# The down projection of an FFN as seven block products, with weight blocks combined ahead of time and kept in DRAM

**Profile.** One profiled execution on the slowest core, in us unless ns is written; L12 is line 12 of the kernel. 1 busy time (PEld: TensorE's weight loads), 2 busy tenths in 40 slices (PEclk: granted clock), 3 DMA queues, 4 the chain that ended last, 5 costly groups with the idle time before them and its releaser, 6 DMA issues. The chain is left out here.

```text
span 3100.5 us, 47313 instructions
## 1 busy us (share of the span) xinstructions
PE 2941.4 (95%) x17916; PEld 2656.7 (86%) x17916; DVE 1519.6 (49%) x2776; ACT 1094.4 (35%) x2284; POOL 903.7 (29%) x1170
## 2 busy tenths in 40 slices
PE   8999799979899999999989997999799999999998
PEld 7777689868899999988878886888679999998887
DVE  3222188875645555533332211888566555554333
ACT  4222277752422222311133222777233222222112
POOL 1000098844344445200000000332344444441000
PEclk9999899989999999999999998999899999999999
DMA  4799577744452222342126985876432222216222
GB/s 150 174 220 245 157 267 254 246 141 123 157 169 65 85 65 78 135 149 79 47 82 190 250 208 169 289 251 221 134 104 72 65 86 65 86 51 222 80 74 87
DMA packets 477553, 448.93 MB, mean 145 GB/s; under 512 B 42080, under 2 KB 400512, under 8 KB 473104
## 3 DMA queue, kind: packets, MB, share of 16 engines
q1 hardware_dynamic: 477328, 445.90, 47.3%
HBM read 293.76 MB, written 165.81 MB: 148 GB/s over the span
## 5 line engine op out<-in xcount | busy, mean ns | idle before, releaser
L212 PE MATMUL ffn_bank<-ffn_x,ffn_w 128*128 128x320 f32 (+1 forms) x2464 | 736.4, 299 | 20.3 <-DVE ffn_p L2034 6.2
L213 PE MATMUL ffn_bank<-ffn_x,ffn_w 128*128 128x320 f32 (+1 forms) x2464 | 734.0, 298 | 0.0
L214 PE MATMUL ffn_bank<-ffn_x,ffn_w 128*128 128x320 f32 (+1 forms) x2464 | 733.8, 298 | 0.0
L212 PEld LDWEIGHTS ffn_bank<-ffn_x,ffn_w 128*128 128x128 f32 x2464 | 472.2, 192 | 23.4 <-issue 14.2
L213 PEld LDWEIGHTS ffn_bank<-ffn_x,ffn_w 128*128 128x128 f32 x2464 | 472.2, 192 | 0.1
L214 PEld LDWEIGHTS ffn_bank<-ffn_x,ffn_w 128*128 128x128 f32 x2464 | 472.2, 192 | 0.0
L213 PE MATMUL ffn_bank<-ffn_wd,ffn_hid 128*128 128x512 f32 x792 | 308.1, 389 | 0.0
L212 PE MATMUL ffn_bank<-ffn_wd,ffn_hid 128*128 128x512 f32 x792 | 308.1, 389 | 0.0
L214 PE MATMUL ffn_bank<-ffn_wd,ffn_hid 128*128 128x512 f32 x792 | 308.1, 389 | 0.0
L2059 DVE TENSOR_TENSOR ffn_hid<-ffn_hraw,ffn_hid 128x768 fp32r<-128x768 f32 (+1 forms) x72 | 64.3, 893 | 322.9 <-ACT ffn_hid L1873 322.9
L1873 ACT ACTIVATE ffn_hid<-ffn_hraw 128x768 fp32r<-128x768 f32 (+1 forms) x72 | 57.0, 791 | 406.1 <-PE ffn_bank L214 392.7
(11 more groups left out here) (263 smaller groups left out, 6269.8 us busy)
## 6 DMA issues: line engine op xcount, KB each, us to landing
ffn_raw<-in_w_gate_up SPq DMA_DIRECT2D x88, 512.0 KB, 5.3
ffn_draw<-in_w_down SPq DMA_DIRECT2D x44, 512.0 KB, 4.8
ffn_ar<-attn_turned SPq DMA_DIRECT2D x36, 512.0 KB, 5.3
fox_ks<-k_split SPq DMA_DIRECT2D x16, 1088.0 KB, 5.0
band_ks<-k_split SPq DMA_DIRECT2D x16, 1088.0 KB, 5.0
hidden<-ffn_s SPq DMA_DIRECT2D x44, 288.0 KB, 2.1
hidden<-ffn_u SPq DMA_DIRECT2D x44, 288.0 KB, 2.3
ffn_hraw<-hidden SPq DMA_DIRECT2D x32, 384.0 KB, 4.6
```

The lines of the kernel that those rows point to most:

```text
L212: pe.matmul(out, xh, wh, start=first, stop=False)
L213: pe.matmul(out, xh, wl, start=False, stop=False)
L214: return pe.matmul(out, xl, wh, start=False, stop=last)
```

**Timings so far.**

| | us |
|---|---|
| Median of 3 runs (lowest, highest) | 3096.85 (3095.39, 3099.46) |
| Span of the profiled execution | 3100.5 |
| PE, share of the span with a matmul under way | 2941.4 (95%) |
| DVE / ACT / Pool busy | 1519.6 / 1094.4 / 903.7 |
| Matmuls in the two down stages | 2376 of 512 columns |
| Matmuls in the two gate and up stages | 7392 of 256 or 320 columns |

**Reference program.**

```
def swiglu(x, w_gate_up, w_down):
    gate, up = jnp.split(x @ w_gate_up, 2, axis=-1)
    return (jax.nn.silu(gate) * up) @ w_down
...
        h = h + swiglu(rms_norm(h, g_ffn[l]), w_gate_up[l], w_down[l])
    y_prompt = rms_norm(h, g_final)
```

**Change tried.** The residual columns and the features are each cut in two: inputs X11, X12 (first and second 11 feature slices of the upper four row tiles), X21, X22 (lower four), weights B11 to B22 (11 slices by 512 columns). The prompt's 8 row tiles times the weights are then seven products of sums of blocks instead of eight products of blocks (`DOWN` = 1, 2, 7, 6, 4, 5, 3). The streams' tile can take no part in the sums; it rides along as a fifth tile where a product's weight block is a plain one or stands in for one (`WITH_STREAMS`: products 1, 2, 5 and 3).

- **Weights.** In rounds 2 to 12 of gate and up SP loads the four blocks of one slice (`load_parts`, 4 x 256 KB), Pool makes four sums of 128x512 in place (`weight_sums`, at events 4, 5, 7 and 8), and SP stores them in a new DRAM tensor `down_sums` (`store_sums`). SP waits there for Pool's last sum, and ahead of the next `load_parts` for the stores.
- **Steps.** The down stage is 77 steps. A step is one feature slice of one product: one weight block of 128x512 (`load_down`, 8 buffers), one block of hidden features of 128x512 (640 with the streams; 4 buffers). ACT splits the weights of step x+2 and the hidden block of step x, DVE makes the low parts in the same order. A load goes out when the step eight earlier is done.
- **Hidden features** stay in SBUF for the whole stage, over the spent x blocks of gate and up. DVE makes their sums there in place (`third_x`, `second_x`, `first_x`, `fourth_x`, 44 operations of 128x512).
- **PSUM.** Four tiles of a product add up in four banks over 11 steps, so the bank changes after each tile, every three matmuls. Products 2, 6, 5 and 3 add on top of an earlier product in the same banks; ACT copies the earlier product to SBUF first (`keep_product`, 12 copies), and DVE adds it to or takes it from the residual rows (20 adds of 128x512). `block_out` and `streams_out` (19 of 128x512) bring the results from PSUM to `h`.
- **End.** The lower four tiles are finished with product 5, the upper four and the streams with product 3; the final norm follows this order (`LOWER + UPPER + (NT - 1,)`).

```diff
+    FC = FT // 2
+    DOWN = (1, 2, 7, 6, 4, 5, 3)
+    STEPS = len(DOWN) * FC
+    WITH_STREAMS = (1, 2, 5, 3)
+    UPPER, LOWER = (0, 1, 4, 5), (2, 3, 6, 7)
+    WS, XS = 8, 4
+    G1, G2 = (6, 7, 0, 2), (1, 3, 5, 4)
...
+                def load_down(s):
+                    if s >= WS:
+                        sp.wait_ge(down_done, step_done(s - WS))
+                    sp.dma_start(weight_source(s), weight_block(s)).then_inc(dw_in[s % WS], 16)
...
+                    if 0 <= f - FIRST_SUM < FC:
+                        store_sums(f - FIRST_SUM)
                     sp.wait_ge(hid1_done, 2 * f + 2)
                     sp.dma_start(hid_d[f, :, 1, :], u3[f % 2][:]).then_inc(hid1_stored[f % 2], 16)
+                    if 0 <= f + 1 - FIRST_SUM < FC:
+                        load_parts(f + 1 - FIRST_SUM)
...
+                        for x in range(4):
+                            load_down(x)
...
+                        for g in range(NB):
+                            sp.wait_ge(prod, products(FT - 1, g, 0))
+                            load_hidden(g)
...
+                load_down(4)
+                for i in range(2):
+                    sp.wait_ge(hid0_stored[i], 16 * (FT // 2))
+                    sp.wait_ge(hid1_stored[i], 16 * (FT // 2))
+                load_down(5)
                 sp.wait_ge(prod, 2 * NB * FT)
...
+                later = {WS + 2 * g: (load_hidden, 8 + g) for g in range(4)}
+                later.update({WS + 7 + j: (load_back, UPPER[j]) for j in range(4)})
+                later.update({WS + 11 + f: (load_lower, f) for f in range(FT)})
+                later.update({WS + 33 + j: (load_back, LOWER[j]) for j in range(4)})
...
+                def weight_sums(c, i):
...
+                    if i == 0:
+                        pool.wait_ge(t_in, 64 * (c + 1))
+                    else:
+                        pool.wait_ge(t_made, 4 * c + i)
+                    pool.tensor_tensor(out=out, in0=in0, in1=in1, op=op).then_inc(t_made, 1)
...
+                def hidden_high(s):
...
+                    if s == XS // 2:
                         act.wait_ge(prod, 2 * NB * FT)
...
+                    if s >= XS:
+                        act.wait_ge(down_done, step_done(s - XS))
+                    for src, cols in hidden_of(s):
+                        last = act.activation(xs[s % XS][:, 0, cols], src, ACT.Copy)
+                    last.then_inc(dxh_ready, 1)
...
+                for x in range(2, STEPS):
+                    if x + 2 < STEPS:
+                        weight_high(x + 2)
+                    hidden_high(x)
+                    if x in (step(2, 2), step(6, 2), step(4, 2)):
+                        for j in range(4):
+                            keep_product(product_of(x - 3), j)
...
+                for j in range(4):
+                    block_out(3, j)
+                    if end:
+                        end.scaled(dve, 3 + j)
+                streams_out(2)
                 if end:
+                    for n in range(7, NT):
+                        end.scaled(dve, n)
...
+                def down(s):
+                    p, c = product_of(s), s % FC
+                    pe.wait_ge(dwl_ready, s + 1)
+                    pe.wait_ge(dxl_ready, s + 1)
+                    x, w = xs[s % XS], ws[s % WS]
+                    for j in range(tiles_in(s)):
+                        if c == 0:
+                            bank_free(p, j)
+                        part = slice(j * P, (j + 1) * P)
+                        first, last = (c == 0 and (p in (1, 7, 4) or (p == 5 and j == 4))), c == FC - 1
+                        ins = product(pe, down_bank(s, j), x[:, 0, part], x[:, 1, part], w[:, 0, :], w[:, 1, :],
+                                      first, last, joined=True)
+                        if (s, j) in tile_done:
+                            ins.then_inc(down_done, 1)
...
-                for q in range(NQ):
-                    for t in range(NT):
-                        down(q, t)
+                for x in range(STEPS):
+                    down(x)
```

More of the change, by code:

```diff
@@ new lines, in _ @@
+                later.update({WS + 11 + f: (load_lower, f) for f in range(FT)})
+                later.update({WS + 33 + j: (load_back, LOWER[j]) for j in range(4)})
+                for x in range(WS, STEPS):
+                    load_down(x)
+                    if x in later:
+                        load, which = later[x]
+                        load(which)
+                    if distances and x == 4 * FC:
+                        distances.all_stored(sp)
+                    if end and x == step(3, 0):
+                        sp.wait_ge(s4_made, 4)
+                        sp.wait_ge(dxl_ready, step(5, 4))
+                        end.load(sp)
@@ L1772, in _ @@
                                 third_sum(f + 1)
+                        if 0 <= f - FIRST_SUM < FC and x in SUMS_AT:
+                            weight_sums(f - FIRST_SUM, SUMS_AT.index(x))
                 if end:
-                    for t in range(NT):
-                        end.rsqrt(pool, t)
+                    for n in range(NT):
+                        end.rsqrt(pool, n)
             @block.scalar
@@ new lines, in keep_product @@
+                def keep_product(p, j):
+                    n = {1: 0, 7: 4, 6: 8}[p] + j
+                    act.wait_ge(down_done, tile_done[step(p, FC - 1), j])
+                    if p == 1 and j == 0:
+                        for i in range(2):
+                            act.wait_ge(hid0_stored[i], 16 * (FT // 2))
+                            act.wait_ge(hid1_stored[i], 16 * (FT // 2))
+                    if p == 6:
+                        act.wait_ge(seventh_added, j + 1)
+                    act.activation((kept1 if p == 1 else kept2)[j][:], down_bank(step(p, 0), j), ACT.Copy
+                                   ).then_inc(m_kept, 1)
```

499 lines of the change are left out of this document (305 added, 194 removed).

**Estimate beforehand.** PE was taken as the bound, busy 95% of 3100.5 us. Terms -59.8 - 6.1 + 3 - 0.5 + 3.4 gave -60 us off the median 3096.85: 3037 us, range 3030 to 3060.

**Outcome.** Change in run time: -1.6%.

The changed kernel takes 3053.54 us (median of four runs, 3046.52 to 3055.46), the kernel before 3098.15 in the runs beside it (four, 3095.39 to 3105.14). The ratio is 0.9844 with a 95% interval of 0.9826 to 0.9862: 48 us faster, between 43 and 54 (the two medians themselves lie 44.6 us apart). The forecast was 60 us, with a range of 37 to 67. The time lies in the range, the direction is right, and the gain is at least a fifth short. The rest of this document is about those missing microseconds: they are chiefly due to one term of the sum that was wrong and one cost that stood in no term, and the experiments say why.

The account below looks back on a forecast made before the run.

Parts of the forecast that it names:

- Matmuls, -59.8: Down projection: 132 fewer matmuls per layer at 0.2267 us each, -59.8 us for both layers.
- The seam, +3: Start of the down stage: PE waits 1.5 us per layer at step 2 for late weight split 4, +3 us.
- the third rival: Down stage: pauses at bank changes drop the clock to 1.2 GHz; half the matmuls slow give 3238 us; chance 0.03.
- The gaps of the last round, -6.1: Last round of gate and up: PE's one standstill in each layer goes away, -6.1 us; 0 if another load is late.
- Preparation inside the stage, 0: Down stage: DVE and ACT work and the loads stay hidden behind PE's matmuls, 0 us.
- The first rival: Down stage: loads come late, 33 short steps lose 0.6 us each, 3077 us; chance 0.10, mostly mild.
- Pool's sums and their DMAs, 0: Eleven gate and up rounds per layer: extra Pool sums and 2 MB per round cost PE 0 us.
- The second rival: Gate and up: 88 Pool sums each hold DVE 1.1 us and reach PE, 3134 us; chance 0.06 in full, 0.08 partial.
- its partial form: Gate and up: Pool's sums cause one PE stall of half a us per round, 3048 us; chance 0.08.
- Its sign: Gate and up, rounds 2 to 12: PE waiting for DVE sums with Pool above 80%.
- The end, -0.5 and +3.4: Behind the last matmul: narrower last DVE operation, -0.5 us in the first layer; five tiles finishing together, +3.4 in the second.
- the mild forms of the first two rivals: Late loads at seam and product borders, 3045 to 3060 us; half a us stall per gate and up round, 3048.

Follow-up runs that it names:

- experiment 5: Changed kernel with ACT's and DVE's parts of hidden slice 2 ahead of weight block 4 at the down stage's start; down 239.2 us per layer, span 3047.8 us.
- experiment 8: Changed kernel with sum stores first, hidden slice 2 first, last three steps tile by tile, sums one round later; 3036.16 us, ratio 0.9786 to the kernel before.
- experiment 3: Changed kernel with Pool's sums kept but the four blocks loaded and stored once per layer; gate and up 517.5 and 511.5 us, span 3042.0 us.
- experiment 4: Changed kernel without Pool's sums, blocks still loaded and stored every round; gate and up 519.3 and 511.5 us, span 3042.5 us.
- experiment 2: Changed kernel with the stores of the sums behind the second hidden half's store; gate and up 545.6 and 537.6 us, span 3094.4 us.
- experiment 1: Changed kernel with the stores of the sums ahead of the first hidden half's store; gate and up 516.5 and 513.0 us, span 3041.7 us.

**Why the prediction was right, and where it fell short.**

- **Matmuls, -59.8: right.** 1056 per layer at 0.2267 us. Without the seam (experiments 5 and 8) the stage is 239.2 instead of 269.1 us, -59.8 for two layers. A change of bank after three matmuls costs nothing, and the clock stays at 1.00 in the whole stage, so the third rival is out. The Trainium skill's case ("TensorE: Matmul & The Clock Gate", A second HAM failure mode: psum-queue depth-cycling), a kernel that cycled through PSUM banks and lost its clock again and again, does not occur here: 443 matmuls per 100 us before and after.
- **The gaps of the last round, -6.1: right.** PE is busy for 22.00 of 22 and 23.00 of 23 us there, and the last round takes 22.4 us in both layers instead of 25.2 and 26.0: -6.4. In experiment 8, where the new waits are gone too, gate and up are 4.1 and 4.8 us shorter than before; the 2.5 us beyond the gaps come, on balance, out of the first three rounds of the stage, whose length in the first layer differs between executions (85.2 to 88.2 us in the ten).
- **The seam, +3: right in size and cause.** 1.30 and 1.21 us, ended by DVE's low part of hidden slice 2 behind the split of block 4; the order change alone removed them.
- **Preparation inside the stage, 0: right.** No PE wait between the seam and the end with DVE at 75 of 100 us. The first rival did not occur.
- **Pool's sums and their DMAs, 0: wrong; this is the step that failed.** The text weighed Pool's busy time (four additions in pauses of 7.1 and 4.6 us), the bytes (0.26 more of the DMA engines) and SP's place (weight loads "that have a round to spare"), each by itself, and each of them holds: experiments 3 and 4 show no cost of either half. What it did not do is follow one set of buffers around. Four buffers that are loaded, summed in place, stored and loaded again make a loop, and its length was in the rows: 9.4 to 11.4 us of Pool work from the first sum to the second hidden product (four sums and a weight sum at 1.3 to 1.7, two hidden products at 0.74 and more, another weight sum at 1.3), four stores and four loads at 0.33 to issue, and two landings of 3.4 to 4.9 us; together some 19 to 24 us against a round of 22.4, too close to be passed over. In the profiled execution it cost 5.3 us of named waits, and the rounds they fall in, rounds 11 to 13 in the first layer and 9 to 13 in the second, take 7.1 us more than 22.4 each.
- **The second rival** was the right place with the wrong mechanism. It had sums that hold DVE for 1.1 us each. Where they come on time they hold it for 0.31 and PE doesn't see it; in the changed kernel the splits are no longer than before. Its sign, PE waiting for DVE's sums, came with Pool at two thirds and not above 80%, and its partial form, half a us per round, 3048, came close to the total for another reason.
- **SP's order at the distance tables: not in the sum.** Four load issues ahead of them and of the next gate and up weights made a wait of 0.78 us one of 3.22, and the clock fell behind it: the round is 3.9 us longer in that execution.
- **The end, -0.5 and +3.4: right for the second layer,** +3.3, with the last scale's end 9.5 us behind the last matmul's where 9.9 was worked out. In the first layer the wait of the next phase's first transpose is 5.2 to 5.7 us after the change and 5.4 before: the 0.5 us did not come.
- **The range held, in part by luck.** The sum was to hold within 8 us with a chance of 0.70, and it missed by 12 (its 3037 by 16.5). The slow end of the range came from the mild forms of the first two rivals, and neither acted as told. Its bounds, added up again, are -63 and -46 instead of -64 and -45, which does not move the range.

The balance of the profiled execution: -60 forecast; in gate and up +7.1 by the loop, +3.9 by the round of the distance tables, -0.3 by the gaps and -3.7 in the first three rounds; +0.8 at the end of the first layer, +3.4 in the stages that the change leaves alone, most of it ahead of the first layer, -0.1 in the tail: -48.9. The -3.7 and the +3.4 lie within what such stages differ between executions, and it is chance that they nearly cancel.

**What to carry to other kernels.**

A buffer that is filled, worked on, emptied and filled again has a turn time: add up its transfers, the work, and whatever stands ahead of each of them in its queue, and compare it with the period of the loop that it is meant to hide in. Shares of busy time don't show it: Pool was at two thirds, the DMA engines at half, and the loop was still too long by 1.4 us per round. The length of Pool's wait doesn't show it either: in the changed kernel's second layer it lies between 5.9 and 8.1 us in every turn after the first and does not grow. What grows is how late the sums start in their round. Late by the same amount in every round is harmless, later each round reaches the bottleneck, and then the position of four stores in a queue was worth 50 us here (experiment 2 against experiment 1).

**What the runs showed that was not expected.**

Pool's in-order queue carried the delay to PE over three engines: behind a load awaited for 7.94 us on Pool, ACT stood idle for 8.24 us, DVE for 5.90 and PE for 1.92, the last three ahead of instructions that have nothing to do with the down projection. And the same gate and up code took 520.0, 525.8 and 526.1 us in the first layer of three executions; the loop's last nine turns there average 23.0, 23.3 and 23.4 us, and why they differ is not shown. With the loop no longer than a round (experiments 1 and 8) PE has no wait of this kind in either layer.
